# Two weight subtractions of a Strassen-like second feed-forward on GpSimd instead of VectorE

## What was changed

The subtractions for t3 (`sum3`) and t1 (`sum1`) are issued by GpSimd, which in this stage had no work; `sum2` and `sum4` stay on VectorE. GpSimd does sum3 and sum1 of a chunk in turn, with the same waits. On VectorE, in the last of the four slabs of a chunk, the split of the first part's weights (`split(n + 1)`) now comes behind `first_tile(i)` instead of ahead of it, and `first_tile` no longer waits for `c_forms`.

```diff
+            def pool_ffn2():
+
+                def sum3(c):
+                    s = chunk_slots(c)
+                    pool.wait_ge(b22_in, 16 * (c + 1))
+                    pool.wait_ge(b12_in, 16 * (c + 1))
+                    pool.wait_ge(*slab_before(c, "t3"))
+                    pool.tensor_tensor(raw_slot(s["t3"])[0], raw_slot(s["b22"])[0], raw_slot(s["b12"])[0], ALU.subtract)\
+                        .then_inc(t3_made, 1)
+
+                def sum1(c):
+                    s = chunk_slots(c)
+                    pool.wait_ge(t2_made, c + 1)
+                    pool.tensor_tensor(raw_slot(s["b12"])[0], raw_slot(s["b22"])[0], raw_slot(s["t2"])[0], ALU.subtract)\
+                        .then_inc(t1_made, 1)
+
+                for c in range(CHUNKS):
+                    sum3(c)
+                    sum1(c)
...
-                def sum3(c):
-                    s = chunk_slots(c)
-                    dve.wait_ge(b22_in, 16 * (c + 1))
-                    dve.wait_ge(b12_in, 16 * (c + 1))
-                    dve.wait_ge(*slab_before(c, "t3"))
-                    dve.tensor_tensor(raw_slot(s["t3"])[0], raw_slot(s["b22"])[0], raw_slot(s["b12"])[0], ALU.subtract)\
-                        .then_inc(t3_made, 1)
-
...
-                def sum1(c):
-                    s = chunk_slots(c)
-                    dve.wait_ge(t2_made, c + 1)
-                    dve.tensor_tensor(raw_slot(s["b12"])[0], raw_slot(s["b22"])[0], raw_slot(s["t2"])[0], ALU.subtract)\
-                        .then_inc(t1_made, 1)
-
...
                 def first_tile(i):
                     square(i, 0)
-                    if i > 0:
-                        dve.wait_ge(c_forms, i)
                     dve.tensor_tensor(S3, A11, A21, ALU.subtract).then_inc(s3_made, 1)
                     low(i, 0, 1, a_forms)
...
                         if j == 3:
                             sum2(c)
-                            sum1(c)
-                            split(n + 1)
                         first_tile(i)
                         if j < 2:
                             split(n + 2)
-                        if j == 2:
-                            sum3(c)
+                        if j == 3:
+                            split(n + 1)
                     n = f2_slabs[11 * c + 4]
                     split(n + 1)
                     second_tile(4 * c + 3)
```

More of the change, by code:

```diff
@@ L1457, in pool_convin @@
                 pool.memset(at(GLU, 4, 542)[:, :, 0:30], 0.0).then_inc(pool_zero, 1)
-            program = {"init": lambda: (pool_init(), pool_norm1()), "mla": pool_heads, "band": lambda: attention(2 * STEPS, STEPS, band_p()), "ssm": pool_ssm, "ffn1a": pool_ffn1, "gla": pool_gla, "convin": pool_convin}
+            def pool_ffn2():
[14 more added lines that the diff above has]
+                    sum1(c)
+            program = {"ffn2": pool_ffn2, "init": lambda: (pool_init(), pool_norm1()), "mla": pool_heads, "band": lambda: attention(2 * STEPS, STEPS, band_p()), "ssm": pool_ssm, "ffn1a": pool_ffn1, "gla": pool_gla, "convin": pool_convin}
             for k, s in enumerate(stages):
```

## The computation

```python
hn = rms_norm_2(h, norm2_g[i])
ff = jnp.square(jax.nn.relu(jnp.einsum('bsd,df->bsf', hn, w_ff1[i])))
h = h + jnp.einsum('bsf,fd->bsd', ff, w_ff2[i])
```

## Where the time went without the edit

| | |
|---|---|
| median of 3 runs | 2012.48 us (2012.13 to 2013.62) |
| the profiled execution | 2013.62 us, span 2011.9 us |
| TensorE (PE) busy | 1978.0 us, 98% |
| VectorE (DVE) busy | 1265.3 us, 63% |
| ScalarE (ACT) busy | 854.3 us, 42% |
| GpSimd (POOL) busy | 110.3 us, 5% |
| chain that ended last | PE 89%, DVE 6%, ACT 2% |

### One profiled run, no edit

The page is one execution under the profiler, slowest core; times in us unless marked ns, Lnnn a source line. Parts: engine busy times, 40 slices in busy tenths (PEclk is TensorE's granted clock), DMA queues, the critical chain, the costliest instruction groups (busy, mean ns, idle before and its releaser), DMA issues.

```text
span 2011.9 us, 23836 instructions
## 1 busy us (share of the span) xinstructions
PE 1978.0 (98%) x9638; PEld 1628.5 (81%) x9638; DVE 1265.3 (63%) x1766; ACT 854.3 (42%) x1190; POOL 110.3 (5%) x120
## 2 busy tenths in 40 slices
PE   7999999999999999999999999999999999999998
PEld 6887788878888888888888687888888888787776
DVE  6757657576444766267368978743444486868776
ACT  5647633456323333133242635542323343433455
POOL 0004300221000000000010300000000000000000
PEclk9999999999999999999999999999999999999999
DMA  4320022222423332332343123223232234224022
GB/s 135 105 84 22 22 84 85 97 69 64 142 89 105 84 100 89 105 91 88 115 126 91 57 76 104 84 84 105 84 105 95 93 126 147 75 93 137 31 96 83
DMA packets 164443, 184.46 MB, mean 92 GB/s; under 512 B 6759, under 2 KB 125798, under 8 KB 164334
## 3 DMA queue, kind: packets, MB, share of 16 engines
q1 hardware_dynamic: 161006, 175.03, 27.4%
q10 hardware_dynamic: 2624, 5.78, 0.9%
q0 software_dynamic: 704, 2.13, 0.4%
HBM read 180.81 MB, written 2.12 MB: 91 GB/s over the span
## 4 chain that ended last, share of the span: by engine, by line
PE 89%; DVE 6%; ACT 2%; issue 1%; DMA 0%; POOL 0%; DVEq 0%; SPq 0%; ACTq 0%; POOLq 0%
PE ps L516 27%; PE ps L517 27%; PE ps L518 27%; PE ps L640 2%; PE ps L675 1%; PE ps L656 1%; DVE WL L2098 1%; ACT WH L1488 1%; DVE slots_r L2098 1%; PE ps L712 1%; DVE arena_r L2983 1%; DVE arena L2976 1%; PE ps L901 1%; ACT HH L1552 0%; DMA W<-in_w_in_dram 0%
## 5 line engine op out<-in xcount | busy, mean ns | idle before, releaser
L516 PE MATMUL ps<-HH,WH 128*128 128x512 f32 (+1 forms) x1464 | 559.0, 382 | 4.2 <-DVE HL L2226 4.2
L517 PE MATMUL ps<-HL,WH 128*128 128x512 f32 (+1 forms) x1464 | 556.1, 380 | 0.0
L2098 DVE TENSOR_TENSOR WL<-W,WH 128x2048 fp32r<-128x2048 f32 (+2 forms) x150 | 340.2, 2269 | 287.7 <-ACT WH L1488 287.2
L518 PE MATMUL ps<-HH,WL 128*128 128x512 f32 (+1 forms) x1336 | 506.5, 379 | 0.0
L1488 ACT ACTIVATE WH<-W 128x2048 fp32r<-128x2048 f32 (+2 forms) x151 | 284.1, 1883 | 185.6 <-DMA W<-in_ffn_w_down_dram 46.8
L516 PEld LDWEIGHTS ps<-HH,WH 128*128 128x128 f32 x1464 | 275.4, 188 | 58.5 <-issue 2.6
L517 PEld LDWEIGHTS ps<-HL,WH 128*128 128x128 f32 x1464 | 275.4, 188 | 51.7 <-issue 0.2
L518 PEld LDWEIGHTS ps<-HH,WL 128*128 128x128 f32 x1336 | 251.3, 188 | 47.1
L516 PE MATMUL ps<-WH,arena_r 128*128 128x512 f32 (+1 forms) x584 | 228.1, 391 | 7.5 <-DVE slots_r L2098 3.4
L518 PE MATMUL ps<-WH,arena_r 128*128 128x512 f32 (+1 forms) x584 | 226.7, 388 | 0.0
L517 PE MATMUL ps<-WL,arena_r 128*128 128x512 f32 (+1 forms) x456 | 176.9, 388 | 0.0
(11 more groups left out here) (400 smaller groups left out, 2608.5 us busy)
## 6 DMA issues: line engine op xcount, KB each, us to landing
W<-in_w_in_dram SPq DMA_DIRECT2D x50, 1024.0 KB, 5.2
W<-in_ffn_w_up_dram SPq DMA_DIRECT2D x44, 512.0 KB, 5.1
arena<-in_w_ff_dram SPq DMA_DIRECT2D x18, 1024.0 KB, 5.4
W<-in_w_gate_dram SPq DMA_DIRECT2D x16, 1024.0 KB, 5.0
W<-in_w_ff_dram SPq DMA_DIRECT2D x14, 1024.0 KB, 5.3
W<-in_ffn_w_down_dram SPq DMA_DIRECT2D x10, 1024.0 KB, 5.1
W<-in_w_out_dram SPq DMA_DIRECT2D x8, 1024.0 KB, 4.9
W<-in_w_branch_dram SPq DMA_DIRECT2D x8, 1024.0 KB, 5.0
```

The lines of the kernel that those rows point to most:

```text
L516: pe.matmul(out_, st[0], mv[0], start=first, stop=False, skip_group_check=chained)
L517: pe.matmul(out_, st[0], mv[1], start=False, stop=False, skip_group_check=chained)
L518: return pe.matmul(out_, st[1], mv[0], start=False, stop=last, skip_group_check=chained)
L2098: dve.tensor_tensor(low[:, 0:n], raw[:, 0:n], plain(WH[:, j % RING, 0:n]), ALU.subtract).then_inc(slab_lo, 1)
```

## On the chip

Run time went up by 1.0%.

| | before | changed |
|---|---|---|
| median | 2012.61 us (2012.13 to 2013.62, 4 runs) | 2032.55 us (2031.23 to 2035.08, 4 runs) |
| the profiled execution's span | 2011.9 us | 2030.1 us |
| TensorE busy | 1978.0 us | 1983.7 us |
| VectorE busy | 1265.3 us | 1281.2 us |
| GpSimd busy | 110.3 us | 149.4 us |

The ratio is 1.0100 (95% interval 1.0083 to 1.0117): 19.9 us slower, outside the range of the prediction. VectorE was given 18 us less work and shows 16 us more busy time.

What follows compares the result with a forecast made beforehand. TensorE was taken to bound the stage, with 7.5 us of waits removable at most. The first part's later split, less two swallowed waits, gave +1.3 us a chunk, +5.2 us in all: 2018 us, range 2009.5 to 2022.

Steps and rivals of the forecast that it cites:

- TensorE's clock: Part products behind the wait for the first part's weights: no clock term; 24 matmuls were put at about 5.45 us each product.
- sum1 blocks VectorE: Behind the fourth slab's sum2: GpSimd's sum1 holds VectorE to about 1733.2 us, so the first part's split ends 1736.4, not 1733.2.
- VectorE slip one square in ahead of the hold: After sum2 ends at 1728.6 us: VectorE runs one 0.7 us square before GpSimd's sum1 holds it.
- the two later waits in the parts are swallowed: In the part products: the other two TensorE waits (arena_r and WL) vanish, leaving +1.3 us a chunk.
- 3.8 us for 2048 elements on GpSimd: GpSimd's subtractions: at most 2 x 1.91 = 3.8 us each, blocking VectorE for as long.
- sum3 falls into slack: Behind the second slab of each chunk: GpSimd's sum3 falls into VectorE's slack, with no loss counted.

## Looking back

### Why the prediction was wrong

The forecast was 2018 us, slower by 5.2 us; the change took the kernel from 2012.6 to 2032.6 us. The direction was right, and so was the mechanism of the delay: GpSimd holds VectorE. One duration was too short, the cost of sum3 was put at nothing, and TensorE's clock was left out.

**The main cause.** A GpSimd subtraction that reads SBUF held VectorE's subtractions and squares still while it ran. In each of the four chunks sum1 on GpSimd (4.9 us) ran over VectorE's S3 (the 256-element subtraction behind the square in `first_tile`), which took 4.6 to 4.7 us instead of 0.43, and the split of the first part's weights, now behind it, ended about 4 us later than before (7.3 us in the first chunk). TensorE, which bounds the stage, waited 4.5 us for it (7.9 us in the first chunk) instead of 0.6, and lost its clock in the wait: granted 0.68 over the 8.3 us behind it, 1.00 before. What shows it: with only sum1 moved, and the new order, the kernel took 2028.1 us, +15.7; with only the order changed, +4.4 us; in a chunk with a GpSimd memset of the same 128x2048 in place of each subtraction, S3 took 0.42 us, TensorE did not wait before the first part, and that chunk took 81.8 us, 2.7 us less than before the change. The memset is shorter too (1.8 us), so this shows what the hold costs and does not promise that gain to a sum. The Trainium skill's "SBUF — State Buffer", section "Who interferes with whom", says that a VectorE instruction with two SBUF inputs contends with a GpSimd instruction that reads SBUF and not with one that only writes; the trace agrees in each of these cases.

**Step that held: sum1 blocks VectorE.** The forecast had VectorE slip one square in ahead of the hold. The square did run at its full speed (0.68 us), but GpSimd started beside it, 0.16 us behind its start, and not after it. The forecast that the two later waits in the parts are swallowed held too: with extra matmuls in TensorE's wait, which kept the clock up, the seven parts took 38.2 us, against 40.2 before, 2.0 us back a chunk.

**Step mis-sized: 3.8 us for 2048 elements on GpSimd.** It was doubled from a 1024-element instruction of 1.91 us and called an upper bound. That one multiplied by a short vector repeated over the elements; sum1 and sum3 read two full operands and took 4.78 to 5.18 us. With sum3's second operand replaced by 16 repeated values the same size took 3.80 us, and a product instead of a difference still 4.88 us. The Trainium skill's "GPSIMD Engine Reference", section "3.1 Elementwise — side-by-side cycle accounting", has 4497 ns for a two-input addition of 2048 float32 elements; the trace's 4.78 us is 6% above it.

For sum1 this error hardly shows in the time, and that is luck. From the end of sum2 to the start of the first part the forecast had 7.8 us, and the trace 7.9: sum1 was 1.1 us longer than forecast, but it ran beside the square and not behind it, so that it ended 5.0 us after sum2 instead of 4.6, and S3 and the low form took 0.5 us behind it instead of 0.8. With the repeated operand sum1's place took 4.00 us, and the stretch was 6.9 us. With sum1 alone on GpSimd the first part started 3.3 us later (three chunks) where 3.2 were forecast, in the changed kernel 3.95 us; the other 0.6 us came from sum3.

**Step that was wrong: sum3 falls into slack.** In the later chunks most of it does: with sum3 alone on GpSimd they lost 0.6 us each, as sum2 ended 0.6 us later. Here the longer duration does count: in the two chunks in which another GpSimd instruction in sum3's place held VectorE's square to 3.85 and 3.88 us instead of 4.84, sum2 ended when it had before the change, 3.6 us ahead of the last matmul of the fourth slab (3.0 us in the changed kernel). The first chunk had no slack. VectorE had no idle time between 1630 and 1648 us of the kernel before; with sum3 on GpSimd its square was held for 4.4 us, and of the 2.29 us that sum3 no longer took from it 1.86 went into a wait for ScalarE. That chunk lost 4.7 us with sum3 alone, and in the changed kernel its wait before the first part was 7.9 us instead of 4.5, 3.4 us more.

**Step left out: TensorE's clock.** The forecast let the parts run at full speed behind a wait that it put at about 3.8 us. The trace shows 0.43 us between matmuls for the first 5.3 us of the first part, against 0.23 at the higher clock. With extra matmuls in the wait, VectorE held as long as ever, the granted clock stayed at 1.00 and the kernel took 2023.7 us: the clock was worth 8.8 us between the medians, 2.2 us a chunk, and 9.6 us by the lengths of the parts in the profiles. This was the largest missing term.

The sum with the terms mended, by the profiles: 5.2 forecast, +0.5 for sum1's own delay (3.33 instead of 3.2 a chunk), +2.5 for sum3 in every chunk (0.62 each), +3.4 for what it cost more in the first, +9.6 for the clock (four chunks of 40.6 - 38.2 = 2.4 us): 21.2 us, against 21.0 read from the stage and 19.9 between the medians.

**The clock cost of the new order alone.** With all sums on VectorE the order made the kernel 4.4 us slower: the first part's weights are ready 1.5 us later, which the forecast had in its chain, and even that wait (2.1 us instead of 0.6) let the clock fall, which it had not. Without the order VectorE's tile work would have stood behind the split; a version with sum1 on GpSimd and the old order was not run, so how the loss divides between the hold and the order is not shown beyond these runs.

### What to carry to other kernels

Work moved to an idle GpSimd was not free here, because VectorE stood still beside it (4.7 us for a subtraction of 0.43). Look in the trace for a VectorE instruction that is too long and ends with GpSimd's, and add GpSimd's duration to whatever VectorE owes next, before counting VectorE's saving. Slack that takes in an instruction in one chunk can be missing in another: the first chunk lost 4.7 us to sum3 and the others 0.6. Price an instruction from a row with the same operands, not just the same size. Where TensorE bounds the kernel, a wait costs its length and, if the clock falls, the slow matmuls behind it (2.4 us a chunk here), so check the granted clock in the stretch behind the wait.

### What the runs showed of the hardware

- GpSimd took 4.78 to 5.18 us for 128x2048 float32 with two full operands, 3.80 and 4.00 us with the second operand 16 repeated values, 5.54 and 5.75 us for a product of one operand with a constant and 1.81 us for a memset. The one-operand form was the slowest.
- Beside that 5.54 us instruction VectorE went on early: a square begun at 1804.26 us ended at 1808.14, while GpSimd's ended at 1809.33. Beside the forms with two full operands VectorE went on within about 0.2 us of GpSimd's end, reckoned back from the end of the held instruction by its usual length.
- TensorE's granted clock stayed at 1.00 behind waits of 0.6 us and 1.2 us, and fell behind waits of 2.1 us (all four chunks of the run with the order alone) and longer. In three of the four 2.1 us cases the first one to three matmuls still ran at the higher clock (0.50 to 0.55 us for the first) and then the clock fell; in the fourth the first already took 0.79 us. What exactly decides it is open.
